# Six expert weight loads issued from ScalarE's queue, and seven modulation sums moved from ScalarE and GpSimd to VectorE

## The edit

Chunks 0 to 5 of layer 0 are issued by ScalarE, on its own queue, behind the same waits as before for their places: chunk 0 after head 3, chunk 1 after the heads, chunks 2 to 4 after the turned attention output (`oT_ps`), chunk 5 between the two root operations of the first norm. SyncE issues chunk 6 and those after it, as before. The list of shared sums is empty, so VectorE does all of them.

```diff
-SHARED = [n for n in range(3 * KD + WITH_HEAD - 1, 3 * KD + WITH_HEAD * HEADS, WITH_HEAD) if n % KD]
+SHARED = []
...
@@ sync
-            sp.wait_ge(conv_ps, 2 * CT)
-            load_chunk(0, 0)
-            sp.wait_ge(conv_ps, 3 * CT)
-            load_chunk(0, 1)
-            sp.wait_ge(oT_ps, 1)
-            for n in (2, 3, 4):
-                load_chunk(0, n)
-            sp.wait_ge(y_ps, 4)
-            load_chunk(0, 5)
             sp.wait_ge(x_ready, 2)
-            load_chunk(0, 6)
+            load_chunk(sp, 0, 6)
...
@@ scalar
+                if h == CT - 1:
+                    act.wait_ge(conv_ps, 2 * CT)
+                    load_chunk(act, 0, 0)
+            act.wait_ge(conv_ps, 3 * CT)
+            load_chunk(act, 0, 1)
+            act.wait_ge(oT_ps, 1)
+            for n in (2, 3, 4):
+                load_chunk(act, 0, n)
+            norm_rstd(0, 0)
+            act.wait_ge(y_ps, 4)
+            load_chunk(act, 0, 5)
+            norm_rstd(0, 1)
-            norm_rstd(0)
```

More of the change, by code:

```diff
@@ L472, in build, with load_chunk @@
         SMALL_LOADS = 5 + 4 * SUBLAYERS
+        def load_chunk(eng, l, n):
+            if n >= PLACES:
+                eng.wait_ge(chunk_used, LAYER_CHUNKS * l + n - PLACES + 1)
+            i, r = n // CHUNKS, n % CHUNKS
+            dst, ld, _ = chunk(l, n)
+            src = (wg_d, wu_d, wd_d)[r // 2][EXPERTS * l + PER_QUAD * i:EXPERTS * l + PER_QUAD * (i + 1),
+                                             :, D * (r % 2):D * (r % 2 + 1)]
+            at = PLACE_ORDER[l][n % PLACES]
+            if at == SPLIT_PLACE:
+                eng.dma_start(M[:, 5120:8192].rearrange("p (e n) -> p e n", e=3), src[0:3].rearrange("e p n -> p e n"))\
+                  .then_inc(ld, 16)
+                eng.dma_start(dst[3], src[3]).then_inc(ld, 16)
+                return
+            at = W[:, 4096 * at:4096 * (at + 1)] if at < 6 else (M[:, 12288:16384], M[:, 8192:12288])[at - 6]
+            eng.dma_start(at.rearrange("p (e n) -> p e n", e=PER_QUAD), src.rearrange("e p n -> p e n")).then_inc(ld, 16)
         @block.sync
@@ L490, in load_ln @@
                 sp.dma_start(ln_b[:, :], lnb_d[s].partition_broadcast(P)).then_inc(ln_ld, 16)
[L492 to L507, removed]
             def load_router(l):
@@ L572, in _ @@
                 load_ada(n)
-            sp.wait_ge(conv_ps, 2 * CT)
-            load_chunk(0, 0)
-            sp.wait_ge(conv_ps, 3 * CT)
-            load_chunk(0, 1)
-            sp.wait_ge(oT_ps, 1)
-            for n in (2, 3, 4):
-                load_chunk(0, n)
-            sp.wait_ge(y_ps, 4)
-            load_chunk(0, 5)
             sp.wait_ge(x_ready, 2)
-            load_chunk(0, 6)
+            load_chunk(sp, 0, 6)
             sp.wait_ge(third_ps, LATE_M)
             for n in range(7, LAYER_CHUNKS):
-                load_chunk(0, n)
+                load_chunk(sp, 0, n)
             w_in = rows8(a["ret_w_in"][0])
@@ L637, in _ @@
             sp.wait_ge(w_lo_ready, RET_PARTS)
-            load_chunk(1, 0)
+            load_chunk(sp, 1, 0)
             load_part(RAW_PARTS + 2)
@@ L642, in _ @@
             sp.wait_ge(ret_ps, 2 * RET_CHUNKS)
-            load_chunk(1, 1)
+            load_chunk(sp, 1, 1)
             load_part(RAW_PARTS + 4)
             sp.wait_ge(ada_used, BLOCKS)
-            load_chunk(1, 2)
+            load_chunk(sp, 1, 2)
             sp.wait_ge(ryT_ps, RH)
-            load_chunk(1, 3)
+            load_chunk(sp, 1, 3)
             sp.wait_ge(y_ps, 8)
@@ L652, in _ @@
                     sp.wait_ge(third_ps, THIRDS)
-                load_chunk(1, n)
+                load_chunk(sp, 1, n)
             load_ln(3)
@@ L681, in h_banks, with norm_rstd @@
                     ins.then_inc(hT_odd, 1)
[L683 to L686, removed]
+            def norm_rstd(s, t):
+                act.wait_ge(var_ready, 2 * s + t + 1)
+                act.activation(rstd[:, t:t + 1], rvar[:, t:t + 1], ACT.Sqrt).then_inc(rstd_made, 1)
             def router(l):
@@ L827, in _ @@
             experts(0)
-            norm_rstd(1)
+            for t in range(TT):
+                norm_rstd(1, t)
             h_banks(2)
@@ L884, in _ @@
                     turned_y(n)
-            norm_rstd(2)
+            for t in range(TT):
+                norm_rstd(2, t)
             h_banks(3)
@@ L890, in _ @@
             experts(1)
-            norm_rstd(3)
+            for t in range(TT):
+                norm_rstd(3, t)
         @block.tensor
```

## What the kernel has to compute

```python
def adaln(c, w, b):
    m = jax.nn.silu(c) @ w + b
    shift, scale, gate = jnp.split(m, 3, axis=-1)
    return shift, scale, gate
...
    for l in range(DEPTH):
        shift, scale, gate = adaln(c, ada_mix_w[l], ada_mix_b[l])
        h = modulate(x, shift, scale)
...
        x = layer_norm(DEEPNORM_ALPHA * x + (1.0 + gate[:, None, :]) * y, ln_mix_g[l], ln_mix_b[l])
        shift, scale, gate = adaln(c, ada_ffn_w[l], ada_ffn_b[l])
        h = modulate(x, shift, scale)
        y = hier_moe(h, moe_rg_w[l], moe_rg_b[l], moe_re_w[l], moe_re_b[l],
                     moe_w_gate[l], moe_w_up[l], moe_w_down[l])
        x = layer_norm(DEEPNORM_ALPHA * x + (1.0 + gate[:, None, :]) * y, ln_ffn_g[l], ln_ffn_b[l])
```

## The kernel as it stood

| | |
|---|---|
| median of 3 runs | 903.29 us (900.76 to 906.18) |
| the profiled execution's own time | 900.81 us |
| its span | 899.0 us |
| busy: PE, VectorE, ScalarE, GpSimd | 749.9, 406.9, 200.0, 114.6 us |
| moved by DMA | 307.71 MB, mean 342 GB/s |
| GB/s in 90 to 157 us (slices 5 to 7 of 22.5 us) | 246, 274, 304 |
| GB/s in slices 9 to 18 | 409, 409, 409, 408, 410, 409, 409, 409, 409, 312 |
| largest shares of the chain that ended last | PE 41%, DMA 30%, VectorE 15% |

### One profiled run, no edit

The page is one execution under the profiler, slowest core; times in us unless marked ns, Lnnn a source line. Parts: engine busy times, 40 slices in busy tenths (PEclk is TensorE's granted clock), DMA queues, the critical chain, the costliest instruction groups (busy, mean ns, idle before and its releaser), DMA issues.

```text
span 899.0 us, 11515 instructions
## 1 busy us (share of the span) xinstructions
PE 749.9 (83%) x4840; PEld 513.4 (57%) x4840; DVE 406.9 (45%) x704; ACT 200.0 (22%) x373; POOL 114.6 (13%) x52
## 2 busy tenths in 40 slices
PE   1399889689998777886987999989879999878883
PEld 1177664366665445533666788868666666545531
DVE  4857988831110011005695977886661111011005
ACT  0025341121111011102223344644222111001100
POOL 1000231020000000031487600000020000000030
PEclk9599999879999999998998999999979999989988
DMA  9989788999999999998694798678498999999994
GB/s 330 363 326 323 246 274 304 386 409 409 409 408 410 409 409 409 409 409 312 215 329 140 278 338 291 237 276 328 143 411 312 409 409 409 408 409 409 409 409 168
DMA packets 94239, 307.71 MB, mean 342 GB/s; under 512 B 10821, under 2 KB 11878, under 8 KB 94058
## 3 DMA queue, kind: packets, MB, share of 16 engines
q1 hardware_dynamic: 91872, 306.85, 89.5%
q10 hardware_dynamic: 2314, 0.10, 0.2%
HBM read 305.89 MB, written 1.05 MB: 341 GB/s over the span
## 4 chain that ended last, share of the span: by engine, by line
PE 41%; DMA 30%; DVE 15%; issue 5%; SPq 3%; POOL 3%; ACT 2%; DVEq 0%; ACTq 0%; POOLq 0%
DMA W<-in_moe_w_up 13%; PE PS L964 8%; PE PS L999 8%; DMA W<-in_moe_w_down 5%; DMA M<-in_ada_mix_w 4%; PE PS L1036 4%; DVE M L1390 4%; PE PS L974 3%; DMA M<-in_moe_w_up 3%; PE PS L1272 2%; PE PS L1274 2%; PE PS L1273 2%; SPq L507 2%; DMA gates<-in_moe_w_up 2%; PE PS L1328 2%
## 5 line engine op out<-in xcount | busy, mean ns | idle before, releaser
L964 PEld LDWEIGHTS PS<-M,x 128*128 128x128 f32 x512 | 123.2, 335 | 9.0 <-issue 6.4
L964 PE MATMUL PS<-M,x 128*128 128x128 f32 x512 | 126.2, 408 | 2.3 <-DVE M L1563 2.3
L1588 DVE TENSOR_TENSOR M<-M,PS 128x256 f32<-128x256 f32 x16 | 9.7, 607 | 229.0 <-ACT M L708 229.0
L999 PE MATMUL PS<-W,M 128*32 128x256 f32 x1344 | 86.5, 405 | 22.9 <-DMA W<-in_moe_w_up 12.1
L999 PEld LDWEIGHTS PS<-W,M 128*32 128x32 f32 x1344 | 46.7, 116 | 64.0 <-issue 27.4
L1348 DVE TENSOR_TENSOR w_lo<-W,w_hi 128x2048 fp32r<-128x2048 f32 x25 | 66.8, 2674 | 21.9 <-ACT w_hi L822 21.8
L1272 PE MATMUL PS<-w_hi,h_hi 128*128 128x512 f32 x176 | 70.6, 401 | 6.2 <-DVE w_lo L1348 6.2
L700 ACT ACTIVATE M<-PS,mod_c 128x128 f32<-128x128 f32 x128 | 48.2, 457 | 104.1 <-PE PS L964 104.1
L1390 DVE SCALAR_TENSOR_TENSOR M<-M,c_silu 128x1024 f32<-128x1024 f32 x49 | 62.9, 1283 | 16.8 <-DMA M<-in_ada_mix_w 11.5
L1274 PE MATMUL PS<-w_hi,h_lo 128*128 128x512 f32 x176 | 69.2, 393 | 0.0
L1273 PE MATMUL PS<-w_lo,h_hi 128*128 128x512 f32 x176 | 69.1, 393 | 0.0
(11 more groups left out here) (278 smaller groups left out, 1067.7 us busy)
## 6 DMA issues: line engine op xcount, KB each, us to landing
W<-in_moe_w_down SPq DMA_DIRECT2D x24, 2048.0 KB, 23.9
W<-in_moe_w_gate SPq DMA_DIRECT2D x21, 2048.0 KB, 23.6
W<-in_moe_w_up SPq DMA_DIRECT2D x21, 2048.0 KB, 23.7
W<-in_ret_w_in SPq DMA_DIRECT2D x24, 1024.0 KB, 6.5
M<-in_ada_mix_w SPq DMA_DIRECT2D x40, 512.0 KB, 5.0
M<-in_moe_w_gate SPq DMA_DIRECT2D x8, 2048.0 KB, 21.9
M<-in_ada_ffn_w SPq DMA_DIRECT2D x24, 512.0 KB, 5.3
M<-in_moe_w_up SPq DMA_DIRECT2D x6, 2048.0 KB, 23.8
```

The costliest lines, as they stand in the source:

```text
L964: ins = pe.matmul(o, xk[:, t, k, :], sel[b][:, t].rearrange("p e s -> p (e s)"), start=(t == 0), stop=(t == TT - 1))
L999: ins = pe.matmul(PS[SLOTS * e:SLOTS * (e + 1), GU, FE * u:FE * (u + 1)], xselT[:, k, SLOTS * e:SLOTS * (e + 1)], w[e][:, FE * kk:FE * (kk ...
```

## Measured

About level: a run takes 0.39% more time than it did.

| | before | after |
|---|---|---|
| median, 20 runs each | 905.98 us (900.76 to 909.96) | 909.34 us (905.62 to 912.7) |
| ratio to before, 95% interval | | 1.0039 [1.0024, 1.0054] |
| the profiled execution: own time, span | 900.81, 899.0 us | 910.17, 908.3 us |

What follows compares the result with a forecast made beforehand. VectorE's sums and the mixer set the pace to about 157 us, then DMA streaming expert chunks. A gain of at most 14 us less 8 to 9 leaves 5 to 6, the sums a draw: 898 us expected, 889 to 907.

Steps and rivals of the forecast that it cites:

- sum of gain and loss: Layer 0's expert stream: 14 us at most gained, 8 to 9 us lost to shared DMA, so 5 to 6 us remain.
- forecast loss: Modulation loads from 136 to 156 us take 2.6 us instead of 1.7, putting PE's first use off by 8 to 9.
- forecast gain: Behind chunk 9, 39 chunks at 409 GB/s take 200 us; the last lands at about 397 instead of 411.2.
- Mechanism: DMA has room to 157 us; early chunks use it, chunk 9 waits for PE, and modulation loads share DMA.
- Two readings: Issue times of the first chunks: chunk 0 at about 100 us, chunk 1 at about 128.
- all five early chunks: Chunk 0 sent at about 100 us, chunk 1 at about 128, chunks 2 to 4 at about 136.
- The sums: On VectorE, seven more sums cost 9.0 us; faster small operations return 7.2 and waits for GpSimd 1.8: a draw.
- The slower side: Contention also holds up attention heads from 100 us; experts 18 us late, DMA idle before chunk 9: 908 us; slower 0.13.

## Review

### Why the prediction was wrong

**The main cause.** Chunks 1 to 4 (expert weight loads of 2.1 MB each), which ScalarE now sends from 134 us on, run beside the modulation loads on which VectorE's chain of sums depends. The two issuing queues split DMA 50.7% to 50.6% of its engines' time, a modulation load takes a median of 9.4 us to land instead of 4.9, VectorE waits 15.2 us for them instead of 2.2, and from VectorE's copies of the attention output to its residual addition, a stretch with twelve of these sums, 34.0 us pass instead of 22.3. Residual, router and PE's first use of a chunk follow that chain, so the experts begin at 201.8 us instead of 187.4. The first chunks are early, but chunk 9 needs a place in the buffers that only PE's first use frees, so DMA stands idle from about 191 to 196 us, until the last modulation sums are done, and from 209 to 213 us, before chunk 9. With only chunks 0 and 1 sent early the stretch took 22.9 us and the kernel 900.0 us, ratio 0.9911 [0.9874, 0.9947] to before; with all of the change it took 909.34 us against 905.98, ratio 1.0039 [1.0024, 1.0054].

What failed is the sum of gain and loss, in both of its terms: the loss came out larger and the gain smaller than forecast. With the forecast loss (8 to 9 us) and the measured gain (8.9), or the measured loss (14.4) and the forecast gain (14), the sum is about nothing; the two misses together make the slower kernel. Point by point:

- **Mechanism, right.** The prediction said that DMA has room up to 157 us, that the gain is capped at chunk 9, and that sharing DMA puts off the residual, the router and PE's first use. All three are in the trace.
- **The loss was mis-sized, the first failed step.** "With half of 409 GB/s each takes 2.6 us, which puts the residual, the router and PE's first use off by up to 10 us. I take 8 to 9." The half was right: from 143.7 to 171.2 us eleven sums start 2.7 us apart in the mean. But before, they started 1.56 us apart (139.2 to 156.3 us) and not 1.7, so eleven steps grew by 12.5 us; a small operation that fell from 0.95 to 0.17 us took 0.8 of it back, and the stretch between the copies and the residual grew by 11.7. That alone is over the 10 that was given as the upper bound, and less than the bound was taken without a row that said why. In all the experts began 14.4 us late: 11.7 of this stretch, 1.0 from the heads, 2.2 that were there at the first head ahead of any early chunk, less 0.5 behind the residual. The 2.2 can't be put down to the early loads, as profiles of the other kernels show 0.7 to 2.3 there, the one with only the sums moved 0.8.
- **The gain was mis-sized too, the second failed step.** The "14 us at most" set 39 chunks at 409 GB/s (200 us) behind chunk 9. In the five kernels with early chunks that stretch took 204.8 to 205.2 us, since 83.0 MB move in it (405 GB/s over 205 us) where 39 chunks are 81.8, and DMA enters it idle or with little in flight. Before it took 213.9. So 8.9 us were to be had and not 14, and 14.4 - 8.9 = 5.5 us is just what layer 0's last chunk was late (416.6 against 411.2 us). Without the 2.2 us of the first head it would be 3.3, near the 3.4 by which the medians differ; with one profile of each kernel this is a fit and no proof.
- **Two readings were off, at little cost.** Chunk 0 left at 108.8 us and not at about 100, chunk 1 at 134.1 and not at about 128; the timeline of SyncE's queue shows when chunks were issued, and not since when their places were free.
- **Fewer chunks reach the same gain.** The prediction counted all five early chunks as worth sending. Two were enough: with chunks 0 and 1 alone the stretch behind chunk 9 was already 205.2 us. Chunks 2 to 4 bought nothing there and cost 11 us of start (201.8 against 190.7).
- **The sums, right.** The seven sums moved to VectorE were called a draw. With them alone moved the kernel took 906.18 us, ratio 0.9992 [0.997, 1.0015]. The small operations fell from 1.07 us in the mean to 0.17 (eight of them, 60 to 150 us). The Trainium skill, page "SBUF — State Buffer", section "Who interferes with whom", says that VectorE in its two-port modes and GpSimd exclude each other for a whole instruction; the trace fits that, since the same operation took up to 2.32 us beside a GpSimd add of 2.34.
- **The slower side, half right.** The prediction named contention that also holds up the attention heads, experts 18 us late and a DMA idle before chunk 9. The late experts (14.4 us) and the idle DMA came. But the heads took only 1.0 us longer than before, and 1.6 to 2.3 us in the three other kernels that send chunk 0 early and have all sums on VectorE. The contention that counted was behind the heads.

What of the early loads did harm was tested by dose. With the same issues from ScalarE but a quarter of the bytes of chunks 2 to 4, the experts began at 196.2 us and the ratio was 0.9975 [0.9949, 1.0001]; the early loads were then in flight until 158.8 us, against 147.6 with chunks 0 and 1 alone and 177.5 with all. With chunk 5 sent 10 us sooner it stayed at 1.0036 [1.0016, 1.0057], so its late issue is no cause. The Trainium skill, page "DMA: Bandwidth & Descriptors", section "Queues, rings and completion order", says that each DMA engine goes round-robin between the queues that have work; the even split of 50.7% and 50.6% agrees.

Left open: with the early loads but the seven sums still shared the kernel took 915.62 us, ratio 1.0101 [1.007, 1.0131], 0.6% above the full change. Its trace shows 4.2 us of waits for GpSimd, but at the end of layer 0 only 1.4 us, or 2.9 counted from the first head.

### What to carry to other kernels

A prefetch on a second queue isn't confined to the holes of the first: here it took half of DMA (50.6% of the engines' time) from the loads of the critical chain, so send only as much as the holes hold. First find the load that the buffers can't take early (here chunk 9), work out how much backlog stands before it (here 8.9 us, at 409 GB/s 3.6 MB, less than two chunks), and prefetch little more than that: two chunks of 2.1 MB gained 0.9% by the ratio (0.6% by the medians), five and a late sixth lost 0.4%. Take the pace of a chain from the starts of its instructions, and go below a bound only where a row says so.

### What the runs showed that I had not expected

- After chunk 9 the rest of layer 0's stream took 204.8 to 205.2 us in five kernels whose experts began anywhere between 190.7 and 203.1 us. From there on the stage is a fixed length here, and what moves its end is PE's first use.
- Issuing a load can hold ScalarE itself: chunk 4, the fourth load of 2 MB within 4 us, took 7.41 us to issue in the changed kernel and 9.97 and 6.97 us in two of the experiments (the early loads with the sums still shared, and chunk 5 sent sooner), where chunks 0 and 1 took 0.40 us each. It cost nothing that these traces show, since in the changed kernel ScalarE's next computation, the root of the norm, started only at 177.2 us.
- A quarter of the bytes of chunks 2 to 4 kept half of the delay: the experts began at 196.2 us, between 190.7 with none of them early and 201.8 with all. How long the early loads were in flight said more than how many bytes they were.
